# Attention: three of the next head's PSUM copies move from ScalarE to VectorE, and VectorE's output scaling moves ahead of its share of the next head

## The edit

VectorE copies k1, k3 and q1 of every head out of PSUM, under two new semaphores, and ScalarE skips them. In VectorE's step the output scaling of step g - 3 now stands ahead of the next head's operations instead of behind them. TensorE waits for the new semaphores where a bank is reused and at the start of a head. What is computed is the same.

```diff
     def pe_ahead(self, e, kind, x, h, bank):
-        freed = {'k': self.k_done, 'v': self.v_done, 'q': self.q_done,
+        freed = {'k': self.k_copied if x % 2 else self.k_done, 'v': self.v_done, 'q': self.q_copied if x == 1 else self.q_done,
...
+    VECTOR_COPIES = (('k', 1), ('k', 3), ('q', 1))
+
     def act_ahead(self, e, kind, x, h):
+        if (kind, x) in self.VECTOR_COPIES:
+            return
...
     def dve_ahead(self, e, kind, x, h):
-        if kind != 'r' or x == 4:
+        if (kind != 'r' or x == 4) and (kind, x) not in self.VECTOR_COPIES:
             return
         src = self.ps[self.bank[(kind, h, x)]]
+        if kind == 'k':
+            e.wait_ge(*self.filled.at((kind, h, x)))
+            e.tensor_copy(out=self.KT[h % 2][:, x * 512:(x + 1) * 512], in_=src).then_inc(*self.k_copied.up((h, x)))
+            return
+        if kind == 'q':
+            e.wait_ge(*self.filled.at((kind, h, x)))
+            e.tensor_scalar_mul(out=self.QT[h % 2][:, x * TB:(x + 1) * TB], in0=src, scalar1=QK_SCALE).then_inc(*self.q_copied.up((h, x)))
+            return
...
         if i == 0:
-            e.wait_ge(*self.k_done.at((h, 2 if h == 0 else 3)))
+            e.wait_ge(*self.k_done.at((h, 2)))
+            e.wait_ge(*self.k_copied.at((h, 3)))
             e.wait_ge(*self.q_done.at((h, 2)))
+            e.wait_ge(*self.q_copied.at((h, 1)))
...
+            if g >= 3:
+                self.dve_outputs(e, *divmod(g - 3, 9))
+            if g < 72:
                 for kind, x, nh in self.ahead(h, i):
                     self.dve_ahead(e, kind, x, nh)
-            if g >= 3:
-                self.dve_outputs(e, *divmod(g - 3, 9))
```

More of the change, by code:

```diff
@@ L268, in signals @@
         self.k_done, self.v_done, self.q_done = s('k_done'), s('v_done'), s('q_done')
+        self.k_copied, self.q_copied = s('k_copied'), s('q_copied')
         self.qr_plain, self.exp_done = s('qr_plain'), s('exp_done')
```

## The program it belongs to

```python
def mla_expand(c_kv, w_ukv):
    kv = (c_kv @ w_ukv).reshape(c_kv.shape[:2] + (N_HEADS_C, QK_NOPE + V_DIM))
    return kv[..., :QK_NOPE], kv[..., QK_NOPE:]
...
def mla_attend(q_nope, q_rope, k_nope, k_rope, v):
    ...
        s = (jnp.einsum('bqhd,bkhd->bhqk', qn, k_nope, preferred_element_type=jnp.float32)
             + jnp.einsum('bqhr,bkr->bhqk', qr, k_rope, preferred_element_type=jnp.float32))
        p = jax.nn.softmax(s * scale, axis=-1).astype(v.dtype)
        return jnp.einsum('bhqk,bkhd->bqhd', p, v)
```

## Baseline

| | before |
|---|---|
| time, median of 3 runs | 2040.98 us |
| profiled execution | 2041.91 us, span 2040.4 us |
| spans of the eight cores | 2033.9 to 2040.4 us |
| TensorE busy | 1869.3 us (92%) |
| VectorE busy | 906.0 us (44%) |
| ScalarE busy | 724.0 us (35%) |
| attention's steps, 1360 to 1605 us: TensorE, VectorE, ScalarE busy | 196.4, 158.2, 162.2 of 245 us |

### One profiled run, no edit

How to read it: one execution, slowest core, us unless ns; L and a number is a source line. 1 busy time by engine, 2 the same in 40 slices (tenths; PEclk the granted TensorE clock), 3 DMA queues, 4 the chain that set the end, 5 groups by cost and what they waited for, 6 DMA issues and landing times.

```text
span 2040.4 us, 30133 instructions; the slowest of 8 cores (2033.9 to 2040.4 us)
## 1 busy us (share of the span) xinstructions
PE 1869.3 (92%) x10604; PEld 893.6 (44%) x10796; DVE 906.0 (44%) x1373; ACT 724.0 (35%) x1121; POOL 330.1 (16%) x383
## 2 busy tenths in 40 slices
PE   2999999998689999999999999888888889999995
PEld 1444444444234444444444444334444434444442
DVE  1222226778683222257312216746666574122157
ACT  1223113345772111134211113556666473111133
POOL 1110024700100101244000024300000000000233
PEclk9999999999899999999999999999999899999998
DMA  9977673830244755606332310556667742423112
GB/s 181 199 119 112 105 108 63 134 59 3 40 74 77 115 97 84 107 20 114 56 51 36 57 29 1 103 94 119 120 118 123 128 83 37 68 39 55 32 42 83
DMA packets 161537, 167.46 MB, mean 82 GB/s; under 512 B 126248, under 2 KB 126956, under 8 KB 161136
## 3 DMA queue, kind: packets, MB, share of 16 engines
q0 software_dynamic: 31424, 119.35, 35.9%
q1 hardware_dynamic: 129968, 46.17, 10.8%
HBM read 245.97 MB, written 8.26 MB: 125 GB/s over the span
## 4 chain that ended last, share of the span: by engine, by line
PE 78%; DVE 8%; issue 6%; ACT 4%; DMA 3%; SPq 0%; POOL 0%; DVEq 0%; ACTq 0%; POOLq 0%
PE ps L701 45%; PE ps L713 21%; DMA big<-w_ada 2%; DVE big L1542 2%; PE ps L833 1%; PE ps L362 1%; PE ps L1423 1%; DVE big L548 1%; PE ps L1422 1%; PE ps L1226 1%; PE ps L1478 1%; PE ps L845 1%; DMA big<-big 1%; DVE big L634 1%; ACT big L1505 1%
## 5 line engine op out<-in xcount | busy, mean ns | idle before, releaser
L701 PE MATMUL ps<-big 128*128 128x512 bf16 x4133 | 910.6, 380 | 8.8 <-DVE big L419 3.4
L701 PEld LDWEIGHTS ps<-big 128*128 128x128 bf16 x4224 | 412.3, 98 | 498.7 <-issue 8.0
L757 DVE TENSOR_TENSOR big<-ps,big 128x512 bf16<-128x512 f32 x264 | 182.4, 691 | 683.9 <-PE ps L701 670.9
L713 PE MATMUL ps<-big 128*128 128x512 bf16 x2064 | 456.1, 379 | 2.6
L740 ACT ACTIVATE big<-ps 128x512 f32<-128x512 f32 x264 | 157.3, 596 | 688.2 <-PE ps L701 688.1
L713 PEld LDWEIGHTS ps<-big 128*128 128x128 bf16 x2112 | 205.9, 98 | 246.8
L634 DVE SCALAR_TENSOR_TENSOR big<-ps,big 128x512 f32<-128x512 f32 x144 | 107.5, 748 | 219.2 <-PE ps L713 198.5
L685 POOL DMA_DIRECT2D big<-w x88 | 47.3, 547 | 756.4 <-PE ps L701 307.1
L454 ACT ACTIVATE big<-big 128x512 bf16<-128x512 f32 x96 | 67.0, 698 | 229.5 <-DVE big L634 198.5
L561 DVE SCALAR_TENSOR_TENSOR big<-big 128x512 f32<-128x512 f32 x144 | 133.5, 927 | 23.5 <-ACT big L529 10.8
L1542 DVE TENSOR_REDUCE big<-ps 128x1 f32<-128x1536 f32 x64 | 112.4, 1756 | 63.1 <-PE ps L1423 63.0
(11 more groups left out here) (157 smaller groups left out, 1310.6 us busy)
## 6 DMA issues: line engine op xcount, KB each, us to landing
big<-w POOLq DMA_DIRECT2D x88, 512.0 KB, 7.2
big<-w_ada POOLq DMA_DIRECT2D x72, 512.0 KB, 9.6
big<-w POOLq DMA_DIRECT2D x32, 704.0 KB, 7.2
big<-xT SPq DMA_DIRECT2D x6, 1024.0 KB, 16.8
yT<-big SPq DMA_DIRECT2D x24, 256.0 KB, 2.0
big<-cp_w_in POOLq DMA_DIRECT2D x6, 512.0 KB, 13.6
big<-cp_w_out POOLq DMA_DIRECT2D x4, 512.0 KB, 15.8
big<-w_o POOLq DMA_DIRECT2D x4, 512.0 KB, 11.6
```

What stands on the lines that cost most here:

```text
L701: o = e.matmul(self.ps[b[m]], lhsT=self.WJ[j % NSLOT][:, m, k, :], rhs=self.H[:, k, sl], start=k == 0, stop=k == KC - 1)
L713: o = e.matmul(self.ps[b], lhsT=self.WC[c][:, j, :], rhs=self.G[:, tb, j, :], start=j == 0, stop=j == NJ - 1)
L757: e.tensor_tensor(out=self.G[:, tb, j, :], in0=self.ps[self.bank[('up', f, j, tb, 1)]], in1=self.TA[self.ta[('up', f, j, tb)]], op=ALU.mul ...
```

## A guess before measuring

Attention was taken as bound by a chain of waits through one shared PSUM bank and ScalarE's queue, no engine or queue full. 7 x 1.2 = 8.4 us plus 0.6 made 9: 2041 - 9 = 2032 us, 8 in 10 between 2024 and 2040.

## On the chip

The kernel needs nearly the same time, 0.25% less.

The changed kernel takes 2036.1 us (median; the kernel before beside it 2040.77 us). The ratio of the two is 0.9975, with a 95% interval of 0.9965 to 0.9984: 0.25% or some 5 us faster. Disturbed executions are left out of all ratios.

What follows compares the result with a forecast made beforehand.

Steps and rivals of the forecast that it cites:

- k1 off ScalarE gives 1.1 us per head: Attention, next head's products: k1's copy on VectorE ends 1.4 us earlier, about 1.1 us of it reaching the scores.
- q1 adds 0.3 us per head: Attention steps: q1 copied by VectorE frees the shared PSUM bank before 1467.97, keeps the lead and may add 0.3 us.
- The three copies fit into VectorE's gaps: VectorE before the maxima: three copies of 0.69 us per head, 2.1 us, should mostly fit gaps of 1 to 1.6 us.
- The feared case: VectorE: copies fall after late output scalings and push each next maximum; 7 x 2.1 = 14.5 us, about 2055 us; no separate chance.
- Moving the output scaling ahead gives nothing: VectorE, scaling before r1's rotation: values product starts earlier, same work before next maximum; counted nothing, at most 0.5 us in some heads.
- The first head's start, shared by two engines, gives 0.6 us: Start of head 0: copies shared by two engines instead of queued on ScalarE give about 0.6 us.
- The sum of 9 us: Whole kernel: seven heads at 1.2 us, 8.4 us, plus about 0.6 us at the first head; 2041 to 2032 us.

## Looking back

### Why the prediction was right in the time and wrong in two of its steps

**The main cause.** The kernel is 0.25% faster (2036.1 us; ratio 0.9975) because VectorE copies k1, k3 and q1 of the next head while ScalarE runs an exponential. That frees the one PSUM bank that all of the next head's products share sooner, and the scores that stand behind the next product start sooner: the step with the products k2 and k3 takes 3.17 us instead of 4.38. With these copies alone, head 0's left on ScalarE, the kernel took 0.9942 (0.9921 to 0.9963) of the time before, nearly 12 us less. The new place of the output scaling alone gave 1.0004. The change as made keeps 5 us of this because TensorE's clock falls to half behind new idle stretches: 12.8 us at half clock per core between the first and the last maximum against 0.6 before. Below, a fall is a stretch at half clock, and r4 is the product for the last rotary queries, made in heads 1, 3 and 5.

**k1 off ScalarE gives 1.1 us per head: right.** The step with k2 and k3 went from 4.38 to 3.17 us, 1.21 us less. No run moved k1 alone, but the trace shows it: the k2 product waited 1.05 us for ScalarE's copy of k1 and now waits for nothing, and the scores behind it need no other of the moved copies.

**q1 adds 0.3 us per head: right mechanism, too small.** The q2 product, which waited 0.35 us for the copy of q1, no longer waits. With the copies alone, the steps with q0, q1, q2 and the first rotary product went from 3.87 + 4.11 to 3.85 + 3.35 us, 0.78 us less; with the whole change 0.58. How much of it is q1's and how much k3's was not tried. The prediction's own two terms, 1.1 and 0.3, make 1.4 us per head; its sum used 1.2.

**The three copies fit into VectorE's gaps: right.** They took 0.69 us each, and VectorE's idle time ahead of the maxima fell from 63.1 to 44.6 us while the steps became shorter. The feared case, each copy pushing the next maximum (7 x 2.1 us, which is 14.7 and not 14.5), did not come.

**Moving the output scaling ahead gives nothing: right in the time, wrong in the reason.** The prediction said that VectorE's work before the next maximum has the same sum. It has, but it held a wait: the rotation of r1 started 0.34 us after VectorE was free, and the scaling now fills that gap. The step fell from 4.92 to 4.37 us, most of it by this wait, a head at the full clock from 31.4 to 30.8 us with the order alone. The values product that waited 1.40 us for the scaling did start without a wait, but what the next step won by it (2.47 to 1.67 us) the one after lost (2.72 to 3.52). In heads 1, 3 and 5 the gain went into TensorE's next wait. It arrived sooner at ScalarE's copies of r4 and stood idle 2.37 instead of 1.69 us, and in 17 of 24 such places the clock fell behind it, each time at a cost of 1.7 us. With 16 products of no use put into that wait of the changed kernel, all of these falls vanished.

**The first head's start, shared by two engines, gives 0.6 us: wrong, and the step that cost most.** The sum took the copies of head 0 as parallel work. But VectorE reached q1 only behind the rotation of r0 and r1, the q2 product waited 1.08 us for its bank, and with the old 1.97 us wait ahead of the first scores the clock fell on four of eight cores, for up to 17 us. Head 0 took up to 36.0 us there instead of 29.2. The first maximum came no earlier (1358.7 us into the span in the mean, 1358.5 before). From the first product that had to wait for a bank (r3) to the first maximum it is 9.2 to 9.6 us on all cores; before it was 8.0 on four cores and 9.5 to 9.6 on the four whose clock fell on the way.

The other four cores of the change did not have the same wait. In the three kernels in which VectorE made head 0's copies, 12 of 24 cores had the wait of the q2 product, and just these 12 fell at the first scores. On the other 12 the clock had fallen some 9 us ahead of the first maximum already, for 3.4 us; TensorE took longer over its products there, the wait was gone, and no fall followed the first scores. In the five kernels in which ScalarE made these copies, not one of 40 cores fell at the first scores, though TensorE waited 1.97 to 2.15 us ahead of them.

The kernel's time is that of its slowest core, and in the profiled execution that was a core with a fall of 17 us at head 0. With head 0's three copies put back on ScalarE and all else as in the change, the falls at head 0 were gone and the ratio was 0.994 instead of 0.9975, some 7 us.

**The sum of 9 us.** The prediction said 9 us and the kernel gained 4.7 (2040.77 to 2036.1). The steps from first to last maximum shrank by 246.3 - 235.2 = 11.1 us in the mean, and by 14.5 to 16.7 us on the four cores without a fall when both kinds of fall were treated (filler products in the wait for r4, head 0's copies put back). From the last maximum to the end it is 434.2 us instead of 432.8, so 1.4 us come back in the tail; its cause was not tried. The mean core gained 9.6 us (2037.7 to 2028.1) and the slowest of the profiled execution 7.3 (2040.4 to 2033.1), as the falls strike cores unevenly. 9 us was near the mean core's gain by luck, by two errors of opposite sign: the gain per head at the full clock was 2.2 us and not 1.2 (1.7 in head 6, and about 2 in head 7, which has no products for a next head and for which the sum had nothing; its cause was not tried), and the falls of the clock, which the prediction did not think of, took part of it back.

The Trainium skill, "TensorE: Matmul & The Clock Gate" (Part 1), says that the gate is set by how busy TensorE has been recently, and has two states for it, 1.2 and 2.4 GHz. The traces here agree: in a fall the granted clock is 0.50 of the full one, and filling the idle wait for r4 removed the falls behind it.

What stays open: why the clock falls behind the wait for r4 on one core and not on another with the same 2.37 us, why it falls early on some cores ahead of the first maximum, and why, with both kinds of fall treated, other falls came at the ends of heads and in heads 6 and 7.

### What to carry to other kernels

When several products share one PSUM bank, the copy that frees it should stand on an engine that is idle at that moment, not behind a long operation in a queue; look for a short product whose releaser is a copy that itself waited in a queue. After shortening a chain, look where TensorE's idle time has gathered: one longer wait can cost as much, through the granted clock, as the shortening saved, as the moved scaling did here (0.6 us won per head, 1.7 us lost per fall, nothing in sum). Look at the granted clock of every core, and treat the first pass of a pipeline by itself, since its queue order differs from that of the steady state.

### What the hardware showed that was not expected

- A wait of TensorE of 2.37 us for the copies of r4 was followed by half clock in 45 of 72 places (17 of 24 with the order alone, 13 with the change, 15 with head 0's copies put back). One of 1.69 us in the same place was followed by it in 2 of 72 (2 of 24 with the copies alone, none in the kernel before and none in the copies alone with head 0's put back). A fall there cost 1.7 us (a head of 34.6 instead of 32.9 us).
- At head 0 a fall lasted up to 17 us and cost 6.8 us (36.0 us with a clock of 0.77 against 29.2), and the clock stayed at half although TensorE was busy for 13.9 of 16.6 us.
- Two waits close together, 1.08 us and 1.97 us with 1.5 us of products between them, were followed by half clock on 12 of 12 cores, the second alone on 0 of 52.
- VectorE's copy of a PSUM bank of 512 columns took 0.69 us, ScalarE's 0.60 us.
